# Latent attention and merging for the last four query tiles, moved into the expert block

### What does this kernel compute?

```python
def layer(x):
    q_mla, row_mla, q_d, k_d, v_d, q_mem, gates = mixer_project(x, ...)
    # latent attention, causal, 8 heads: k and v from the 256 latent columns of row_mla
    k = concat(einsum('bsc,chn->bshn', ckv, w_uk), k_pe); v = einsum('bsc,chv->bshv', ckv, w_uv)
    o_mla = softmax(q @ k.T * MLA_SCALE + causal) @ v
    # three dilated groups, merged by their softmax denominators
    o_dil = sum_g softmax_g(lse_g) * o_g
    h = x + (g0 * (o_mla @ w_o_mla) + g1 * (o_dil @ w_o_dil) + g2 * (o_mem @ w_o_mem)) @ w_out
    # experts: top 16 of 128 x 128 product keys for each of 8 heads
    eidx, gate = product_keys(rmsnorm(h) @ w_pq, sub_keys)
    a = gelu(einsum('td,tkd->tk', xn, u_tab[eidx])) * gate
    return h + einsum('tk,tkd->td', a, v_tab[eidx])
```

### What was edited?

`latent_attention` and `combine_groups` work on query tiles 0 to 3 only (`EARLY = 4`): loops over four tiles, and 512 instead of 1,024 keys per head. Latent rows and rotary keys of all tokens are stored to DRAM, as are the transposed inputs. In the expert block two new streams do the last four tiles: `late_latent_streams` (32 units of one head and one query tile, 0.65 turn apart, from turn 20) and `late_combine_streams` (four tiles, from turn 44.5). The scores of a unit take the two banks that were `psc` and `ptu`, now one tile of 1,024 columns. The third pass of the prompt moves from turn 20 to turn 51.7 with shorter steps and waits for the merged tiles; the choice of experts for tile 4 starts at turn 108 at half the pace; sample latent, window and tail streams start later with shorter steps. The semaphores of the new streams and of the sample's latent stream are shared, with offsets.

```diff
+EARLY = 4
...
-            with eng.Fori(0, NTP // 2) as t:
+            with eng.Fori(0, EARLY // 2) as t:
...
-                    sp.dma_start(qT[u][:, :], a.qT[:, ds(hd, 1), 0:SEQ].squeeze(1)).then_inc(q_loaded[u], 16)
+                    sp.dma_start(qT[u][:, :], a.qT[:, ds(hd, 1), 0:EARLY * P].squeeze(1)).then_inc(q_loaded[u], 16)
...
+def late_latent_streams(nc, a, r, sb, wide, banks, turns, start, per, before):
+    NB = NTP - EARLY
+    C = H_MLA * NB
+    HALF = 512
+    lo, hi = banks
+    ckvT, mask = sb("ckvT", [P, 2, SEQ]), sb("mask", [P, P])
+    kT, qT = [sb(f"kT{u}", [QK, SEQ]) for u in range(2)], [sb(f"qT{u}", [QK, NB * P]) for u in range(2)]
+    w, v, o = [[sb(f"{n}{u}", shape) for u in range(2)] for n, shape in (("w", [P, 2, NOPE + V_DIM]), ("v", [P, NTP, V_DIM]), ("o", [P, NB, V_DIM]))]
+    p, pT = [sb(f"p{u}", [P, SEQ]) for u in range(2)], sb("pT", [P, NTP, P])
+    nm, nb, l, rl = sb("nm", [P, 2]), sb("nb", [P, 2]), sb("l", [P, 2]), sb("rl", [P, 2])
+    s, z = turns.stage(loaded=16 * 4, w_loaded0=32 * H_MLA // 2, w_loaded1=32 * H_MLA // 2, k_product=2 * H_MLA, k_copied=2 * H_MLA,
+                       v_product=H_MLA, v_copied=H_MLA, scores_ready=C, max_found=C, bias_ready=C, probs_ready=C, turned_lo=C, turned_hi=C,
+                       copied_lo=C, copied_hi=C, sum_inverted=C, attended=C, o_ready=C, stored0=16 * H_MLA // 2, stored1=16 * H_MLA // 2)
+    w_loaded, stored = (s.w_loaded0, s.w_loaded1), (s.stored0, s.stored1)
+    w_loaded_z, stored_z = (z.w_loaded0, z.w_loaded1), (z.stored0, z.stored1)
+    wkv = a.w_kv_up.rearrange("(k p) (h c) -> p k h c", p=P, h=H_MLA)
+    at = lambda n: start + 2 * per + per * n
...
+    def tensor(pe):
+        def keys(hd):
+            u = hd % 2
+            pe.wait_ge(w_loaded[u], w_loaded_z[u] + 32 * (hd // 2 + 1))
+            if hd:
+                pe.wait_ge(s.v_copied, z.v_copied + hd)
+                pe.wait_ge(s.copied_lo, z.copied_lo + (hd - 1) * NB + 2)
+                pe.wait_ge(s.o_ready, z.o_ready + (hd - 1) * NB + 2)
+            for c in range(2):
+                for k in range(2):
+                    mm = pe.matmul((lo, hi)[c][0:NOPE, :], w[u][:, k, 0:NOPE], ckvT[:, k, c * HALF:(c + 1) * HALF], start=(k == 0), stop=(k == 1))
+                mm.then_inc(s.k_product, 1)
+        def values(hd):
+            u = hd % 2
+            pe.wait_ge(s.k_copied, z.k_copied + 2 * hd + 1)
+            for t in range(NTP):
+                for k in range(2):
+                    mm = pe.matmul(lo[:, t * V_DIM:(t + 1) * V_DIM], ckvT[:, k, t * P:(t + 1) * P], w[u][:, k, NOPE:], start=(k == 0), stop=(k == 1))
+            mm.then_inc(s.v_product, 1)
+        def scores(n):
+            hd, b = n // NB, n % NB
+            u, e = hd % 2, (EARLY + b + 1) * P
+            if b == 0:
+                pe.wait_ge(s.k_copied, z.k_copied + 2 * hd + 2)
+            if n:
+                pe.wait_ge(s.probs_ready, z.probs_ready + n)
+            q = qT[u][:, b * P:(b + 1) * P]
+            pe.matmul(wide[:, 0:HALF], q, kT[u][:, 0:HALF], start=True, stop=True)
+            pe.matmul(wide[:, HALF:e], q, kT[u][:, HALF:e], start=True, stop=False)
+            pe.matmul(wide[:, e - P:e], r.ident, mask, start=False, stop=True).then_inc(s.scores_ready, 1)
+        yield start
+        pe.wait_ge(s.loaded, z.loaded + 16 * 4)
+        keys(0)
+        values(0)
+        yield start + 1.2 * per
+        scores(0)
+        for n in range(C):
+            hd, b = n // NB, n % NB
+            u = hd % 2
+            yield at(n)
+            if n + 1 < C:
+                scores(n + 1)
+            yield at(n) + 0.35 * per
+            pe.wait_ge(s.probs_ready, z.probs_ready + n + 1)
+            if n:
+                pe.wait_ge(s.copied_lo, z.copied_lo + n)
+                pe.wait_ge(s.o_ready, z.o_ready + n)
+            if b == 0:
+                pe.wait_ge(s.v_copied, z.v_copied + hd + 1)
+            elif b == 2 and hd + 1 < H_MLA:
+                pe.wait_ge(s.v_copied, z.v_copied + hd + 2)
+                pe.wait_ge(s.k_copied, z.k_copied + 2 * hd + 4)
+            for k in range(EARLY):
+                mm = pe.transpose(lo[:, k * P:(k + 1) * P], p[n % 2][:, k * P:(k + 1) * P], r.ident)
+            mm.then_inc(s.turned_lo, 1)
+            for k in range(b + 1):
+                mm = pe.transpose(hi[:, k * P:(k + 1) * P], p[n % 2][:, (EARLY + k) * P:(EARLY + k + 1) * P], r.ident)
+            mm.then_inc(s.turned_hi, 1)
+            yield at(n) + 0.75 * per
+            pe.wait_ge(s.copied_lo, z.copied_lo + n + 1)
+            pe.wait_ge(s.copied_hi, z.copied_hi + n + 1)
+            for k in range(EARLY + b + 1):
+                mm = pe.matmul(hi[:, 0:V_DIM], pT[:, k, :], v[u][:, k, :], start=(k == 0), stop=(k == EARLY + b))
+            mm.then_inc(s.attended, 1)
+            if b == 1 and hd + 1 < H_MLA:
+                yield at(n) + 0.9 * per
+                keys(hd + 1)
+                yield at(n) + 0.95 * per
+                values(hd + 1)
+    def scalar(act):
+        def copy_keys(hd):
+            u = hd % 2
+            for c in range(2):
+                act.wait_ge(s.k_product, z.k_product + 2 * hd + c + 1)
+                if hd > 1:
+                    act.wait_ge(s.scores_ready, z.scores_ready + (hd - 1) * NB)
+                act.copy(kT[u][0:NOPE, c * HALF:(c + 1) * HALF], (lo, hi)[c][0:NOPE, :]).then_inc(s.k_copied, 1)
+        def exp(n):
+            e = (EARLY + n % NB + 1) * P
+            act.wait_ge(s.bias_ready, z.bias_ready + n + 1)
+            if n > 1:
+                act.wait_ge(s.turned_hi, z.turned_hi + n - 1)
+                act.wait_ge(s.sum_inverted, z.sum_inverted + n - 1)
+            act.activation(p[n % 2][:, 0:e], wide[:, 0:e], ACT.Exp, bias=nb[:, n % 2:n % 2 + 1], scale=MLA_SCALE,
+                           accum_out=l[:, n % 2:n % 2 + 1]).then_inc(s.probs_ready, 1)
+        yield start + 0.5 * per
+        copy_keys(0)
+        yield at(0) - 0.2 * per
+        exp(0)
+        for n in range(C):
+            hd, b = n // NB, n % NB
+            yield at(n) + 0.5 * per
+            act.wait_ge(s.turned_hi, z.turned_hi + n + 1)
+            if n:
+                act.wait_ge(s.attended, z.attended + n)
+            act.copy(pT[:, EARLY:EARLY + b + 1, :].rearrange("p k t -> p (k t)"), hi[:, 0:(b + 1) * P]).then_inc(s.copied_hi, 1)
+            if n + 1 < C:
+                yield at(n) + 0.6 * per
+                exp(n + 1)
+            if b == 1 and hd + 1 < H_MLA:
+                yield at(n) + 0.92 * per
+                copy_keys(hd + 1)
+    def vector(dve):
+        def copy_values(hd):
+            dve.wait_ge(s.v_product, z.v_product + hd + 1)
+            dve.tensor_copy(v[hd % 2].rearrange("p t e -> p (t e)"), lo[:, :]).then_inc(s.v_copied, 1)
+        def maximum(n):
+            e, c = (EARLY + n % NB + 1) * P, slice(n % 2, n % 2 + 1)
+            dve.wait_ge(s.scores_ready, z.scores_ready + n + 1)
+            dve.tensor_reduce(nm[:, c], wide[:, 0:e], AX.X, ALU.max, negate=True).then_inc(s.max_found, 1)
+            dve.wait_ge(s.max_found, z.max_found + n + 1)
+            dve.tensor_scalar(nb[:, c], nm[:, c], MLA_SCALE, None, ALU.mult).then_inc(s.bias_ready, 1)
+        yield start + 1.1 * per
+        copy_values(0)
+        yield at(0) - 0.4 * per
+        maximum(0)
+        for n in range(C):
+            hd, b = n // NB, n % NB
+            u, c = hd % 2, slice(n % 2, n % 2 + 1)
+            if n + 1 < C:
+                yield at(n) + 0.4 * per
+                maximum(n + 1)
+            yield at(n) + 0.45 * per
+            dve.wait_ge(s.turned_lo, z.turned_lo + n + 1)
+            if n:
+                dve.wait_ge(s.attended, z.attended + n)
+            dve.tensor_copy(pT[:, 0:EARLY, :].rearrange("p k t -> p (k t)"), lo[:, :]).then_inc(s.copied_lo, 1)
+            dve.reciprocal(rl[:, c], l[:, c]).then_inc(s.sum_inverted, 1)
+            yield at(n) + 0.85 * per
+            dve.wait_ge(s.sum_inverted, z.sum_inverted + n + 1)
+            dve.wait_ge(s.attended, z.attended + n + 1)
+            if b == 0 and hd > 1:
+                dve.wait_ge(stored[u], stored_z[u] + 16 * (hd // 2))
+            dve.tensor_scalar(o[u][:, b, :], hi[:, 0:V_DIM], rl[:, c], None, ALU.mult).then_inc(s.o_ready, 1)
+            if b == 1 and hd + 1 < H_MLA:
+                yield at(n) + 0.97 * per
+                copy_values(hd + 1)
+    return Streams(sync, scalar, vector, tensor), tuple((stored[u], stored_z[u] + 16 * H_MLA // 2) for u in range(2))
...
+def late_combine_streams(nc, a, r, sb, banks, turns, start, per, before):
...
+    def sync(sp):
+        yield start - per
+        for sem, value in before:
+            sp.wait_ge(sem, value)
+        for i in range(NB):
+            rows = slice((EARLY + i) * P, (EARLY + i + 1) * P)
+            if i > 1:
+                yield at(i - 1) + 0.1 * per
+                sp.wait_ge(s.o_ready, z.o_ready + i - 1)
```

(88 more changed lines are left out.)

330 lines of the change are left out of this document (184 added, 146 removed).

### What did one profiled run look like?

One profiled execution on the slowest core, in us unless ns is written; L12 is line 12 of the kernel. 1 busy time (PEld: TensorE's weight loads), 2 busy tenths in 40 slices (PEclk: granted clock), 3 DMA queues, 4 the chain that ended last, 5 costly groups with the idle time before them and its releaser, 6 DMA issues.

```text
span 5257.5 us, 53206 instructions
## 1 busy us (share of the span) xinstructions
PE 3284.3 (62%) x16918; PEld 1708.0 (32%) x16918; DVE 2504.6 (48%) x6026; ACT 591.8 (11%) x1574; POOL 2111.9 (40%) x2221
## 2 busy tenths in 40 slices
PE   6699646797788557876856666666633263333334
PEld 3355335576667333322322222222211041100000
DVE  2011334545114667656555566555575554456520
ACT  1000122322001000000002111211200010000000
POOL 0000100100000235656665555555565555567766
PEclk8899877898899779987977778787865556656667
DMA  5912533201444688999999999999999999999999
GB/s 195 316 58 73 196 114 105 74 24 44 168 154 170 249 338 318 411 406 411 414 404 395 366 381 356 373 364 357 363 375 391 380 412 413 415 401 409 395 375 364
DMA packets 579444, 1567.68 MB, mean 298 GB/s; under 512 B 72537, under 2 KB 241721, under 8 KB 577322
## 3 DMA queue, kind: packets, MB, share of 16 engines
q0 software_dynamic: 305664, 1110.68, 54.1%
q1 hardware_dynamic: 218586, 351.88, 19.2%
q10 hardware_dynamic: 54960, 102.27, 5.7%
HBM read 1495.59 MB, written 117.67 MB: 307 GB/s over the span
## 4 chain that ended last, share of the span: by engine, by line
DMA 20%; PE 19%; DVE 15%; POOL 9%; issue 7%; SPq 2%; ACT 1%; ACTq 0%; DVEq 0%; POOLq 0%
DMA peer_ub<-in_peer_u,peer_eid 12%; DVE peer_ub L2527 10%; POOL peer_ub L2409 5%; PE peer_acc L2649 5%; PE peer_bank L2101 4%; POOL peer_vb L2428 3%; DMA peer_vb<-in_peer_v,peer_eidT 3%; PE peer_bank L1237 2%; SPq L1545 2%; DMA peer_arena<-in_cache_dil 1%; PE peer_bank L2129 1%; PE peer_psc L1252 1%; DMA peer_arena<-in_w_out 1%; PE peer_bank L2153 1%; PE peer_psc L1249 1%
## 5 line engine op out<-in xcount | busy, mean ns | idle before, releaser
L2527 DVE CUSTOM_DVE_ANT_0 peer_ub<-peer_ub,peer_xp 128x1024 f32<-128x1024 f32 x1056 | 1225.5, 1216 | 681.5 <-DMA peer_ub<-in_peer_u,peer_eid 639.6
L2409 POOL DMA_INDIRECT peer_ub<-in_peer_u,peer_eid x1024 | 994.8, 971 | 1350.4 <-DVE peer_act_in L2527 714.0
L2649 PE MATMUL peer_acc<-peer_vb,peer_Z 128*32 128x512 f32 x4000 | 746.7, 886 | 844.6 <-DMA peer_vb<-in_peer_v,peer_eidT 844.3
L2428 POOL DMA_INDIRECT peer_vb<-in_peer_v,peer_eidT x1000 | 972.5, 972 | 454.7 <-issue 276.8
L2649 PEld LDWEIGHTS peer_acc<-peer_vb,peer_Z 128*32 128x32 f32 x4000 | 138.1, 143 | 1302.5 <-DMA peer_vb<-in_peer_v,peer_eidT 956.3
L268 PE MATMUL proj_acc<-w_in,xT 128*128 128x436 f32 x1152 | 426.8, 534 | 44.0 <-DMA w_in<-in_w_in 40.7
L2101 PE MATMUL peer_bank<-peer_arena 128*128 128x256 f32 (+1 forms) x1152 | 354.0, 461 | 83.3 <-issue 54.5
L1237 PE MATMUL peer_bank<-ident,peer_arena 128*128 128x128 f32 x1024 | 217.5, 319 | 198.1 <-DVE peer_arena L1422 151.0
L268 PEld LDWEIGHTS proj_acc<-w_in,xT 128*128 128x128 f32 x1152 | 220.8, 192 | 249.6 <-issue 244.6
L2101 PEld LDWEIGHTS peer_bank<-peer_arena 128*128 128x128 f32 x1152 | 222.6, 195 | 207.7 <-issue 187.0
L488 POOL TENSOR_TENSOR lat_ytmp<-lat_y,lat_ytab 128x192 f32<-128x192 f32 x36 | 21.3, 591 | 642.7 <-DMA lat_ytab<-in_rope_dil 640.6
(11 more groups left out here) (406 smaller groups left out, 4124.7 us busy)
## 6 DMA issues: line engine op xcount, KB each, us to landing
peer_arena<-in_gate_blocks SPq DMA_DIRECT2D x72, 512.0 KB, 3.5
peer_arena<-in_cache_mla ACTq DMA_DIRECT2D x256, 144.0 KB
peer_arena<-in_cache_mla SPq DMA_DIRECT2D x256, 144.0 KB
out<-in_cache_dil ACTq DMA_DIRECT2D x8, 4088.0 KB, 84.5
peer_arena<-in_query_blocks SPq DMA_DIRECT2D x48, 512.0 KB
peer_arena<-in_cache_dil SPq DMA_DIRECT2D x144, 128.0 KB, 16.9
peer_ub<-in_peer_u,peer_eid POOLq DMA_INDIRECT x1024
peer_vb<-in_peer_v,peer_eidT POOLq DMA_INDIRECT x1000
```

The costliest lines, as they stand in the source:

```text
L2409: pool.indirect_dma_start(ub[n % RING_U][e][:, :], None, a.peer_u, bass.IndirectOffsetOnAxis(ap=at, axis=0)).then_inc(u_loaded[n % RING_U] ...
L2428: pool.indirect_dma_start(rows[e][:, :], None, a.peer_v, bass.IndirectOffsetOnAxis(ap=eidT[t % 2][:, token:token + 1], axis=0)).then_inc(l ...
L2527: ins = dve.tensor_tensor_reduce(out=ub[n % RING_U][e][:, :], in0=ub[n % RING_U][e][:, :], in1=xp[:, :], scale=1.0, scalar=0.0, op0=ALU.mu ...
L2649: mm = pe.matmul(acc[c][e * NS:(e + 1) * NS, :], Z[:, e, j, :], rows[e][:, c * 512:(c + 1) * 512], start=(j == 0), stop=(j == V_TURNS(t) - 1))
```

### How long did it take before?

| what | value |
|---|---|
| median of 3 runs | 5248.82 us (5246.76 to 5261.54) |
| the profiled execution | 5259.14 us, its span 5257.5 us |
| latent attention block | about 1022 to 1283 us of the span |
| merging block | about 1283 to 1345 us |
| expert block | from about 1345 us |
| PE, DVE, ACT, POOL busy over the span | 62%, 48%, 11%, 40% |
| DMA | 1567.68 MB, mean 298 GB/s |
| queue of the gathers | 1110.68 MB in 305664 packets |

### What did the forecast say?

The prediction took DMA to bound the kernel from about 1,850 us on, with TensorE binding latent attention and short waits merging before. It summed 5,249 - 170 + 25 + 60 + 10 = 5,174, rounded to 5,170 us, range 5,080 to 5,250.

### What happened to the run time?

New time over old: 1.0144, so slower.

The changed kernel took 5330.17 us (median of 4 runs, 5317.59 to 5336.93) against 5252.40 us (5246.76 to 5261.54) for the kernel before: a ratio of 1.0144, 95% interval 1.0117 to 1.0170, slower by about 78 us. The profiled execution took 5324.69 us, its span is 5322.7 us.

What follows compares the result with a forecast made beforehand.

Steps and rivals of the forecast that it cites:

- the work ahead shrinks by about 170 us: Latent attention and merging ahead of the experts: 115 to 120 us left of 262, 33 of 60, about 170 us removed.
- the second loads and stores cost about 25 us: Extra transfers of the moved work: some 10 MB, 25 us at 404 GB/s if DMA is the limit.
- the attention stretch (turns 20 to 44) would be longer than DMA asks by 50 to 70 us: Expert block with 32 packed units: 273 us of TensorE work against 260 us of DMA, plus waits; 50 to 70 us longer.
- the named way to slower: New attention units take 13 us instead of 7, queues idle 190 us, time about 5,290 us; chance of slower 0.12.
- the clock would be below full: In the attention stretch, in-order engines add waits while the clock is below full; no size of its own.
- the later streams lose about 10 us: Later streams of the expert block, packed tighter, lose 10 us or so.
- The total: Whole kernel: 5,249 - 170 + 25 + 60 + 10 = 5,174, rounded to 5,170 us.

### Why was the prediction wrong?

**The main cause of the measured outcome.** The change frees 170 to 180 us ahead of the expert block, and the moved attention costs about as much inside it: without the new attention stream the changed kernel takes 5157.4 us instead of 5330.2, a difference of 173 us. In turns 20 to 44, where it runs, TensorE and DVE mostly take turns instead of overlapping, and the gathers wait for them. What makes the change a net loss are the due times that had to move for it: the old kernel with only the new due times takes 5323.7 us instead of 5247.9, 76 us more. Both losses come with a lower share of busy DMA queues, which bound this block before: 0.61 in turns 20 to 44, where it is 0.94 without the new stream, and 0.96 instead of 1.00 in turns 90 to 178.

**That the work ahead shrinks by about 170 us: right.** The first dot of the experts starts 180 us earlier (1588.4 against 1768.5 us), of which 5 us lie ahead of the latent attention block. Counted from the start of that block, the first dot comes after 574 us instead of 749. In the traces of all eight kernels that were run it is 572 to 579 us with four tiles in the block and 744 to 749 us with eight, so the 170 us hold.

**That the second loads and stores cost about 25 us: the bytes are right, the time is only in part known.** From the first dot on the changed kernel moves 9.5 MB more (10 were foreseen). The merging streams bring 4.3 MB of them, and with the new due times and merging but no attention the block takes 9 us more than with the new due times alone (3369.5 against 3360.4 us from the first dot to that of turn 263). The attention's 5.2 MB were not separated from its work. In turns 20 to 44, where the stream runs, the queues are busy at a share of 0.61.

**That the attention stretch (turns 20 to 44) would be longer than DMA asks by 50 to 70 us: the step that failed first.** With the new attention stream left out these turns take 225 us; with it they take 390 us, so the term is 165 us. The prediction took the larger of two loads, 273 us of TensorE work against 260 us of gathers, and put the rest of its 50 to 70 us on waits without a row that gives them. The gathers were sized too high: rows of V are fetched from about turn 31 on only, a tile after their rows of U, so that these turns hold some 150 gathers instead of 196. The TensorE total came out near (283 us), but by luck: the stream adds 238 us where 200 were reckoned, and the rest is 45 us where 73 were.

What the sum had wrong is the overlap. The stretch lasts 390 us while TensorE works for 283 and DVE for 222 us. By the times of their instructions one or the other is at work in 383 us, both at once in 123 us only, and neither in 7 us. A unit goes from TensorE (scores) to DVE (maximum), ScalarE (exponential), TensorE (transposes), DVE and ScalarE (copies), TensorE (products) and DVE (scaling), and there is one buffer for scores and one for the transposed part of each half. Four dots of 1.2 us stand in the same DVE queue between these steps. While DVE waits for TensorE (67, 50 and 30 us at its three longest kinds of wait) the dots wait too, their buffers stay taken, and GpSimd holds its gathers: 185 us of that wait in this stretch, where it is 37 us without the stream.

Three changed kernels bear this out. Leaving out the maximum took 35 us of DVE work and one hand-over per unit out and shortened the stretch by 27 us, although DVE was the less busy engine. Leaving out products took 71 us of TensorE work out and shortened it by 62 us. In both the two engines still worked at once for only 106 and 115 us. Units spread over 27 turns instead of 21 still cost 145 us instead of 162 over turns 20 to 112. So the larger of two busy sums is the wrong sum here. Whether a second score buffer, or the dots ahead of the waits, would bring the overlap was not tried.

The page "TensorE: Matmul & The Clock Gate" of the Trainium skill lists, in the table of specifications at its head, strict first-in-first-out queues for ScalarE, VectorE and GpSimd. The trace agrees: in this stretch the dots waited 0.4 us for their rows in all, so the rows had landed when DVE reached the dots, while DVE stood for 67 us at its copies of values alone until TensorE was done.

**That a unit might take 13 us instead of 7 and bring the time to 5,290 us, the named way to slower: close in its mechanism.** In turns 24 to 40 of the changed kernel 16 turns last 280 us, so 0.65 turn is 11.4 us a unit. In the old block a unit, long and short ones mixed, took 4.1 us (262 us for 64). The 32 units cost 165 us where this way had 190. The time is 40 us above its 5,290 all the same, since the price of the new due times was not in it. This way was given too small a chance.

**That the clock would be below full: right in kind, without a term of its own.** The granted clock is 0.76 of full speed in the attention stretch and 0.99 in the old block (1040 to 1280 us), a mean of the two levels 1.2 and 2.4 GHz. The products of weights and values rose from 274 to 347 ns on average: of 416 in the new stream 215 ran at full clock and took 279 ns, 191 at half and took 424 ns. An estimate from the same trace: if all TensorE instructions of the stretch took what their kind takes at full clock, their summed time would be a fifth lower, which is 56 of 283 us; at the rate at which removed TensorE work came back (62 of 71 us) the clock has some 50 of the 165 us. No run isolates it.

**That the later streams lose about 10 us: the second step that failed.** No row stood behind the 10 us. The new due times alone cost 76 us, without a byte more, and nearly all of it lies in two places. Turns 90 to 178, with the sample's latent attention, move 470 MB before and 469 MB after, and take 1324 instead of 1261 us. Turns 52 to 90, with the moved prompt pass, move 190 MB in both and take 480 instead of 467 us. Turns 178 to 232 grow by 34 us as well, but hold 17 MB more, which take 42 us at 406 GB/s; that is made up for by fewer bytes in turns 20 to 52.

The kernel before with its sample latent stream alone squeezed, started at turn 100 instead of 90 and with 0.93 instead of 1.1 turn a chunk, takes 5290.4 us instead of 5250.5: 40 us more. Its turns 100 to 166 grow from 952 to 1017 us, and DMA's share there falls from 0.98 to 0.96, its rate from 364 to 350 GB/s. The whole run moves the same 1567.68 MB, so a kernel bound by bytes alone would not lose by this. But gathers and chunks share the same in-order engines: with the same chunks beside fewer turns a turn takes 15.4 us instead of 14.4, and the turns that are rid of chunks do not win as much. With all the new due times GpSimd's wait for dots in turns 90 to 178 is 354 us instead of 293. Which of the other moves costs the remaining 36 us was not tried.

**The total.** The sum was -170 + 25 + 60 + 10, or 5,174 us. By the runs: 5248 + 76 for the schedule gives 5324; freeing the two blocks while merging and its transfers come in takes 166 us off, to 5157; the new attention adds 173, to 5330. In the traces, from the first dot to that of turn 263, the same steps read 3294 us before, 3360 with the schedule, 3370 with merging and 3538 with the attention.

### What carries over to other kernels?

Where streams share in-order queues with the loop that bounds the kernel, add up what a moved step does on every engine the loop also uses. The larger of two busy sums is only a floor and their sum a ceiling if one of the two is always at work: here 283 and 505 us, and 390 were measured. Before work is moved under a loop, run the new due times of everything else alone: here that part cost 76 us and was invisible in the listing of the moved work. Compare stretches that move the same bytes; a longer stretch that also holds more of them may have lost nothing. In this kernel a stretch with full DMA queues had no slack for a tighter neighbour: 470 MB took 63 us longer once the buffers of the gathers came free later.

### What did the runs show that had not been expected?

The low clock of TensorE does not keep the queues from being nearly full while the loop runs alone: with the new stream left out, turns 20 to 44 ran at a granted clock of 0.52, with TensorE busy for 45 of 225 us and a DMA share of 0.94. And DMA's own rate hangs on what is beside the gathers: the share of 0.98 in turns 100 to 166 of the kernel before gives 364 GB/s, the share of 1.03 with gathers alone in the changed kernel 409 GB/s. The profile of the kernel before shows the same by queue: the gathers move 1110.68 MB in 54.1% of the engines' time, the other two large queues 351.88 MB in 19.2% and 102.27 MB in 5.7%, which is about a tenth less a unit of time.
